# Constant-tile matmuls on TensorE in the waits of a two-layer encoder trunk

### What does this kernel compute?

```python
h = x
h = h + even_mixer(rmsnorm(h, ev_norm_mix), ev_w_in, ...)             # w_in: 1024 x 3584
h = h + swiglu(rmsnorm(h, ev_norm_ffn), w1, w3, w2)                   # width 2816
u = glu(rmsnorm(h, od_norm_mix) @ w_pw1 + b_pw1)
u = silu(layernorm(causal_depthwise_conv(u, w_dw) + b_dw))            # 31 taps
h = h + u @ w_pw2 + b_pw2
hf = rmsnorm(h, od_norm_ffn)
top_val, top_idx = top_k(hf @ w_router, 2)                            # 8 experts
h = h + sum_e gate[:, e] * swiglu(hf, w1[e], w3[e], w2[e])            # width 3584
out = rmsnorm(h, final_norm)
```

### What does the change do?

A helper `spin(n, bank)` issues n f32 matmuls of the constant identity with 256 columns of the constant tile, into a PSUM bank. No instruction reads these results. It is called at ten places of TensorE's program.

```diff
+            def spin(n, bank):
+                for _ in range(n):
+                    pe.matmul(ps[:, bank, 0:256], ident, cst[:, 0:256], start=True, stop=True)
...
             pe.wait_ge(cst_in, 16)
+            spin(4, 0)
             turn_stream(0, 4)
+            spin(8, 0)
...
                 to_stream(U_OUT + 2 + b, 2 + b, N_OUT, 0)
+            spin(9, 7)
             turn_stream(1, 4)
+            spin(2, 0)
...
                 to_stream(U_DOWN + j, j, N_DOWN, 4)
+            spin(9, 0)
             turn_stream(2, 0)
...
                     ins.then_inc(conv_turned, 1)
+            spin(9, 0)
             for t in range(TT):
                 pe.wait_ge(ln_ready, t + 1)
...
                 to_stream(U_PW2 + j, j, N_PW2, 4)
+            spin(9, 0)
             turn_stream(3, 0)
...
             ins.then_inc(logits_done, 1)
+            spin(1, 0)
             pe.wait_ge(lgT_done, 1)
...
             ins.then_inc(lg_turned, 1)
+            spin(3, 0)
             pe.wait_ge(mask_ready, 1)
...
             for r in range(2):
                 gather(1, r, 1)
+                spin(2, 0)
             with pe.Fori(0, E) as e:
```

### What does the profiler show before the change?

The page is one execution under the profiler, slowest core; times in us unless marked ns, Lnnn a source line. Parts: engine busy times, 40 slices in busy tenths (PEclk is TensorE's granted clock), DMA queues, the critical chain, the costliest instruction groups (busy, mean ns, idle before and its releaser), DMA issues.

```text
span 1506.1 us, 20748 instructions
## 1 busy us (share of the span) xinstructions
PE 1442.2 (96%) x7632; PEld 1237.9 (82%) x7633; DVE 1180.4 (78%) x948; ACT 979.2 (65%) x814; POOL 103.6 (7%) x125
## 2 busy tenths in 40 slices
PE   6998999999888999999999999999999999999997
PEld 6997999988766788788788878878878887887886
DVE  4776555437965798899799889889979988988986
ACT  5543344335873676777777677677777767767774
POOL 0411000003850000000000000000000000000000
PEclk9999999999988999999999999999999999999999
DMA  9734564563403699999899999999999999999993
GB/s 291 227 124 142 184 194 168 195 196 127 140 15 126 236 351 360 349 353 363 332 360 363 344 352 354 360 344 356 362 329 363 355 347 348 355 366 335 355 364 113
DMA packets 202975, 425.31 MB, mean 282 GB/s; under 512 B 7682, under 2 KB 52866, under 8 KB 202930
## 3 DMA queue, kind: packets, MB, share of 16 engines
q1 hardware_dynamic: 202066, 421.56, 79.2%
q0 software_dynamic: 864, 3.15, 0.6%
HBM read 423.63 MB, written 1.05 MB: 282 GB/s over the span
## 4 chain that ended last, share of the span: by engine, by line
PE 87%; ACT 4%; DVE 4%; issue 2%; POOL 2%; DMA 1%; ACTq 0%; SPq 0%; POOLq 0%; DVEq 0%
PE ps L1201 27%; PE ps L1203 26%; PE ps L1202 26%; PE ps L1418 2%; PE ps L1485 2%; DVE w_lo L322 2%; POOL work L505 2%; ACT w_hi L317 1%; ACT diag L666 1%; PE ps L1270 1%; DMA raw<-in_ev_w_in 1%; ACT xs L645 1%; ACT xT_hi L712 1%; PE ps L1432 0%; PE ps L1433 0%
## 5 line engine op out<-in xcount | busy, mean ns | idle before, releaser
L322 DVE TENSOR_TENSOR w_lo<-raw,w_hi 128x2048 fp32r<-128x2048 f32 x399 | 910.4, 2295 | 188.1 <-ACT w_hi L317 187.4
L317 ACT ACTIVATE w_hi<-raw 128x2048 fp32r<-128x2048 f32 x399 | 763.4, 1917 | 236.8 <-PE ps L1203 224.2
L1201 PE MATMUL ps<-w_hi,xT_hi 128*128 128x512 f32 (+1 forms) x960 | 373.8, 389 | 11.0 <-DVE w_lo L322 9.4
L1203 PE MATMUL ps<-w_hi,xT_lo 128*128 128x512 f32 (+1 forms) x960 | 367.9, 383 | 0.0
L1202 PE MATMUL ps<-w_lo,xT_hi 128*128 128x512 f32 (+1 forms) x960 | 367.0, 382 | 0.0
L1201 PE MATMUL ps<-w_hi,act_hi 128*128 128x512 f32 x600 | 236.7, 394 | 2.4 <-DVE act_lo L1024 1.2
L1202 PE MATMUL ps<-w_lo,act_hi 128*128 128x512 f32 x600 | 234.3, 391 | 0.0
L1203 PE MATMUL ps<-w_hi,act_lo 128*128 128x512 f32 x600 | 234.3, 390 | 0.0
L1201 PEld LDWEIGHTS ps<-w_hi,xT_hi 128*128 128x128 f32 x960 | 180.5, 188 | 47.4 <-DVE w_lo L322 12.7
L1203 PEld LDWEIGHTS ps<-w_hi,xT_lo 128*128 128x128 f32 x960 | 180.4, 188 | 36.2
L1202 PEld LDWEIGHTS ps<-w_lo,xT_hi 128*128 128x128 f32 x960 | 180.7, 188 | 33.4
(11 more groups left out here) (204 smaller groups left out, 909.9 us busy)
## 6 DMA issues: line engine op xcount, KB each, us to landing
raw<-in_od_moe_w SPq DMA_DIRECT2D x336, 1024.0 KB, 6.9
raw<-in_ev_ffn_w SPq DMA_DIRECT2D x33, 1024.0 KB, 5.3
raw<-in_ev_w_in SPq DMA_DIRECT2D x14, 1024.0 KB, 9.7
raw<-in_od_w_pw SPq DMA_DIRECT2D x12, 1024.0 KB, 5.2
raw<-in_ev_w_out SPq DMA_DIRECT2D x4, 1024.0 KB, 4.9
h<-in_x SPq DMA_DIRECT2D x2, 512.0 KB, 3.7
out<-xs SPq DMA_DIRECT2D x4, 256.0 KB, 2.1
row<-in_ev_norm_mix POOLq DMA_DIRECT2D x1, 512.0 KB, 6.8
```

What stands on the lines that cost most here:

```text
L317: act.activation(hi_unit(k), raw[:, k % RAW, :], ACT.Copy).then_inc(hi_done, 1)
L322: dve.tensor_tensor(lo_unit(k), raw[:, k % RAW, :], hi_unit(k).bitcast(F32), ALU.subtract).then_inc(lo_done, 1)
L1201: pe.matmul(into, a_hi, b_hi, start=start, stop=False)
L1203: return pe.matmul(into, a_lo, b_hi, start=False, stop=stop)
```

### How fast was the old version?

| what | value |
|---|---|
| time, median of 3 runs (all) | 1504.99 us (1504.95, 1504.99, 1508.93) |
| span of the profiled execution | 1506.1 us |
| PE, PEld busy | 1442.2 us (96%), 1237.9 us (82%) |
| DVE, ACT, POOL busy | 1180.4 us, 979.2 us, 103.6 us |
| mean granted TensorE clock | 0.981 |
| PE's longest waits, by source line | L1251 for xs 17.8 us (7 times), L1365 for diag 6.4, L1381 for xs 4.1 |
| DMA | 425.31 MB, mean 282 GB/s |

### Faster or slower?

New time over old: 0.9959, so close to no change.

With the change the kernel took 1501.37 us (median of 5 runs, 1499.79 to 1501.52), and the kernel before 1507.49 us beside it (5 runs, 1504.95 to 1508.93). The ratio of the times is 0.9959, 95% interval 0.9948 to 0.9970: 0.41% faster, about 6 us. The two profiled executions differ by as much, 1506.1 and 1499.7 us of span, so their traces can be set against each other. Each is one execution, however, and the one of the kernel before is among its slower ones: its mean granted clock is 0.981, and of 21 other runs of that kernel the five with 0.981 or 0.982 took 1507.38 to 1509.03 us, the six with 0.986 took 1504.59 to 1505.19.

What follows compares the result with a forecast made beforehand. TensorE was taken to bound the kernel where the change acts, at the lower clock after each border. Gains of 1.3, 1.2, about 3, and 3.0 less 0.5, with zero at the start, made 8 us: 1497 us, range 1489 to 1504.

Steps and rivals of the forecast that it cites:

- the one at LayerNorm: LayerNorm border: the 4.08 us wait just holds nine repetitions, and 9 us of low clock behind it give about 3 us.
- the sum: All places together: 8 us gained, from the first border, second border, LayerNorm border, router and start.
- The main cause: Behind the borders: where repetitions in the waits keep the clock up, the matmuls run at twice the rate.
- what TensorE gains ahead of the experts carries through to the end: Experts: TensorE's order sets when they begin, so the whole 8 us carries through to the end.
- One repetition: Added f32 matmul of 256 columns: two instructions, about 0.5 us, so nine take 4.5 us at the full clock.
- The border into the SwiGLU: First border: matmuls from 151 to 155.4 us shrink by 2.2 us, about 0.9 is lost, 1.3 us gained.
- the border into the pointwise stage: Second border: likewise 1.2 us gained.
- The start: Kernel start: four repetitions take about 3.5 us and delay the transposes, eating the warm first unit's gain: zero.
- Router and the third border together: Router: two gathers could halve, counted at 3.0 us, less 0.5 for nine repetitions overrunning the shorter waits ahead.
- The strongest way to the other side: Clock falls despite repetitions, each takes 1 us, five borders come 2 us later each: 1515 us; chance of slower 0.09.

### Why was the prediction right, and where a step missed?

The prediction gave 1497 us from 1504.99, 8 us faster, with a range of 1489 to 1504. Measured were 1501.37 us and a gain of 6 us. Of the 4.4 us between forecast and time, 2.5 lie in the starting value: 1504.99 us was the median of three runs, and five gave 1507.49. The direction and the cause held; of the terms, the one at LayerNorm was too large for most executions, and the sum left out what the clock does in waits that the change doesn't fill.

The main cause is the one foreseen: matmuls behind a wait ran at 1.2 GHz and now run at 2.4. In the three stretches that the prediction read (150 to 160, 340 to 350 and 440 to 450 us) the granted clock was 0.73, 0.66 and 0.55, and with the change it is 1.00 in each. The surest part is the router's section. With only its eight repetitions the kernel took 1502.63 us, a ratio of 0.9972 (0.9961 to 0.9983), and in its profile the two gathers took 2.0 us each where they take 3.8 and 3.6 in the kernel before. From the logits to the first expert, six executions with the repetitions took 16.06 to 18.46 us (mean 17.1), two without them 20.25 and 19.84 (mean 20.0): about 2.9 us, close to half of the whole gain. The forecast counted with the clock held for part of the time there, and so it was: in four of the six the first gather still took 3.0 to 3.8 us, and in the other two 2.03.

That what TensorE gains ahead of the experts carries through to the end held as well. The stretch from the first expert to the end is 1010.87 us before and 1010.85 with the change, although the DMA engines are busy there throughout (share 0.97 from 550 to 1000 us).

One repetition was sized at 0.5 us and took 0.43. Nine are 3.9 us, so they cost less at a border than the 0.9 us that the sum took off at the first.

The border into the SwiGLU was to give 1.3 us and gave 1.90 between the two profiles; the border into the pointwise stage was to give 1.2 and gave 1.64. But three executions without repetitions there, whose program is the same up to there, took 195.19, 193.83 and 193.24 us in the first stretch and 62.00, 60.06 and 62.09 in the second, against 193.3 and 60.35 in all five with them. So the repetitions turn a cost that comes in some executions into none, and their mean worth is about 0.8 and 1.0 us. The two executions with short stretches, 193.24 and 60.06 us, kept a clock of 0.99 and 1.00 behind the empty wait, so it is the clock that shortens a stretch, and not the repetitions in themselves. Where the clock would have stayed up anyway they cost up to 0.3 us (60.35 against 60.06). TensorE being busy "in nearly every microsecond" around the borders, as the prediction read it, fits the first (9.77 of 10 us) and not the second (7.11 of 10).

The step that failed is a term of the sum: filling the 4.08 us wait ahead of LayerNorm's transposes was to give about 3 us, from 9 us of low clock behind it. The wait does hold the nine repetitions (0.20 us of it stay idle), and the two profiles show 2.56 us. In three of the four executions with these nine but without any in the next wait, however, the stretch took 34.3 us and not 32.7: the clock fell behind the next wait, 1.84 us for `act_lo` (VectorE's half of the split activations), which the change leaves empty. The mean over these four is 33.9 us, against 34.7 in the three without (35.26, 33.44, 35.34), so the term is about 0.8 us and not 3, as far as four executions and three tell. The 9 us of low clock were those of one execution: behind the same unfilled wait the granted clock from 440 to 450 us was 0.55, 0.64 and 0.95. With the second wait filled too the stretch took 32.70 us in one execution, and the kernel 1499.6 us.

The start was counted as zero. Without the twelve repetitions there the kernel took 1500.83 us beside the change's 1501.37, and the seventh group of the recurrence's score matmuls began at 94.00 us beside 93.90. That step held.

Router and the third border together were counted at 2.5 us; the two profiles show 2.83 + 0.39 = 3.2. In the mean the third border, into the router, is worth less: 6.31, 5.67 and 6.31 us without repetitions against 5.92 in the five executions with them, 0.2 us. The mean values of the places, 0.8 + 1.0 + 0.8 + 0.2 + 2.9 = 5.7 us, come near the 6 us measured; the 8 us forecast were too many by what LayerNorm lacks, while the errors of the other terms cancel, which is luck.

What the sum left out: in the change's profile 1.5 us went behind 97.6 us, where TensorE waits 1.77 us for VectorE's gating product (`work`) and then runs at 1.2 GHz for a few microseconds; the kernel before has the same wait without that loss. Another 1.2 us went in the convolution's taps, its matmuls on TensorE, where the clock fell behind a wait of 6.4 us in both kernels, and where ScalarE waited 0.9 us for the slow taps with the change and not before. These 2.7 us are most of what separates the profiles' 6.4 us from the 9.3 us that the filled places gave. Filling the wait ahead of the taps as well held the clock there, but then the `diag` tiles that ScalarE makes for the taps set the pace (TensorE waited 20 times for them, 5.1 us in all), and that kernel took 1501.8 us.

The strongest way to the other side was that the clock falls in spite of the repetitions, for 1515 us. At the three borders into matmul stages that happened in none of the five profiled executions with repetitions there. In the router's section it happened in part, behind waits of 0.5 and 1.1 us for VectorE that the repetitions there leave: the clock was 0.68 from 479 to 484 us with the change, and with the taps' wait filled too the first gather still took 3.76 us.

The Trainium skill, on its page "TensorE: Matmul & The Clock Gate" under "What's actually happening", says that the default state is throttled and that activity releases it, and that the warm-up of one and the same kernel varies between runs. This case agrees on the first: with the array kept active across the border ahead of 346 us the stretch took 60.33 to 60.37 us in five executions. On the second, what varies here is whether the clock falls behind one and the same idle wait: left idle for 2.04 us, the stretch took 60.06, 62.00 and 62.09 us.

### What carries over to other kernels?

Where a trace shows matmuls at half rate behind a wait, filling the wait with matmuls that need no data brings that time back, if TensorE is what the stretch waits for; where another engine sets the pace, as at the convolution's taps, it brings little. Fill every wait of a chain, since the clock can fall in the next empty one, and size the filling to the wait by the measured 0.43 us a repetition. Don't take what one trace shows behind an idle wait for the mean: look at several executions before a term of the sum is set from it.

### What did the runs show of the hardware?

A wait of 1.77 us was followed by 1.2 GHz in two executions (0.57 from 98 to 102 us with the change), and the same wait was followed by 2.4 GHz in the six others. What decides between them is not shown. The 6.4 us wait ahead of the taps was followed by 1.2 GHz in each of the seven executions that left it empty.

The scatter of the kernel before, 1504.59 to 1509.03 us in 21 runs, goes with the clock: the six runs with a mean granted clock of 0.986 took 1504.59 to 1505.19 us, the five with 0.981 or 0.982 took 1507.38 to 1509.03. With the change five runs lie within 1.7 us, at 0.993 to 0.995.
